# Causal mask of dilation 16 as a TensorE bias, first loads reordered, mixer B's reciprocals one job later

### Which function is being tuned?

```
proj = rmsnorm(x, gain) @ w_in                       # 1024 -> 3328
q_a, k_a, v_a, g_a, q_b, k_b, v_b, g_b = split(proj)
q, k = rope(rmsnorm(q)), rope(rmsnorm(k))            # per head of 64, both mixers
o_a = banded_attention(q_a, k_a, v_a, 127, sinks)    # causal, 8 heads, 2 kv heads
o_b = merge of banded_attention at dilation 1, 4, 16 # query t reads t - j*dil, j = 0..128, 8 heads
      merged: sum(p v over all three) / sum(p over all three)
out = x + concat(o_a * silu(g_a), o_b * silu(g_b)) @ w_out
```

### What was edited?

The masks of dilation 16 become biases of 0 and -1e30, which TensorE adds to the scores by a product with the unit matrix before the scores' own matmuls; those 48 jobs have no VectorE product. Mixer B's Ln and Exp of the reciprocal, and the divide behind them, stand one job later. In the first block ScalarE scales the last 8 of the 26 weight halves, VectorE takes two of the four copies of the turned x, ScalarE's queue issues two x tiles, two weight halves are loaded before the wait for x, and the loads of the tables and of x tiles 4 to 7 come later. The output weights are loaded in 8 pieces from the ninth token group on, in place of one load at the start of the attention.

```diff
 # project(): who scales the weights, who copies the turned x
+    def wait_scaled(e, h):
+        if h < NHV:                      # NHV = 18: halves scaled by VectorE
+            e.wait_ge(s_w, h + 1)
+        else:
+            e.wait_ge(s_wa, h - NHV + 1)
...
 # scalar
+        def scale_weights(h):
+            c0 = WCOLS[h // 2]
+            e.wait_ge(d_ws[h % NWS], 16 * (h // NWS + 1))
+            for x in range(4):
+                dc = 4 * (h % 2) + x
+                i = e.activation(out=w16[:, dc, c0:c0 + 256], in_=wst[h % NWS][:, x, :], func=AF.Identity,
+                                 scale=gain_sb[:, dc:dc + 1])
+            i.then_inc(s_wa, 1)
+        e.dma_start(out=ident_sb[:], in_=T["ident"]).then_inc(d_const, 16)
+        e.dma_start(out=gain_sb[:], in_=T["gain_pc"]).then_inc(d_const, 16)
+        for k in (2, 3):
+            load_x_tile(e, k)
         for j in range(4):
             squares(j)
             rms(j, j + 1)
-            if j >= 1:
-                keep_turned(j - 1)
-        keep_turned(3)
+        for j in (2, 3):
+            keep_turned(j)
...
+                if n == 0 and i >= 9:
+                    scale_weights(NHV + i - 9)
+            elif kind == "vb" and n == 0:
+                scale_weights(NHV + 4 + i)
 # vector
-        for j in range(4):
-            scale_x(j)
+        scale_x(0)
+        scale_x(1)
+        keep_turned(0)
+        scale_x(2)
+        keep_turned(1)
+        scale_x(3)
         for h in range(4):
             scale_weights(h)
-        weights_at = {0: (4, 5), 1: (6, 7), 3: (8, 9), 5: (10, 11), 6: (12, 13), 8: (14, 15), 9: (16, 17), 10: (18, 19),
-                      11: (20, 21), 12: (22, 23)}
+        weights_at = {0: (4, 5), 1: (6, 7), 3: (8, 9), 5: (10, 11), 6: (12, 13), 8: (14, 15), 9: (16, 17)}
 # gpsimd: weight loads
-        e.wait_ge(d_xt[1], 64)
         for h in range(10):
+            if h == 2:
+                e.wait_ge(d_xt[1], 64)
             load_weights(h)
 # sync: x tiles 0 and 1 only; tables of block 1 at chunk 6; x tiles 4 to 7 wait for TensorE
-        for k in range(4):
+        for k in range(2):
             load_x(k)
...
                 if n == 0 and 3 <= i < 7:
+                    e.wait_ge(s_pj, i + 1)
                     load_x(4 + i - 3)
 # attend(): tensor, scores(k)
+            biased = J.mask >= NMASK     # now NMASK = 4: the two masks of dilation 16 are biases
+            if biased:
+                e.wait_ge(d_mb, 48)
+                for h in range(2):
+                    e.matmul(st[:, h, :], lhsT=unit_sb[:], rhs=bias_sb[:, J.mask - NMASK, :], start=True,
+                             stop=True, skip_group_check=True)
...
-                                 rhs=queries(Qc[sl][p, :]), start=True, stop=True)
+                                 rhs=queries(Qc[sl][p, :]), start=not biased, stop=True, skip_group_check=True)
 # attend(): tensor, values(k)
-            e.wait_ge(s_mask, k + 1)
+            if J.mask < NMASK:
+                e.wait_ge(s_mask, by_factor(k))
+            else:
+                e.wait_ge(s_exp, k + 1)
 # attend(): scalar
-            g = ended(k, 1)
+            g = ended(k, 2)
             if g is not None and GROUPS_OUT[g].kind == "tok" and GROUPS_OUT[g].c >= 4:
                 reciprocal(g)
 # attend(): vector, mask(k); the divide of mixer B moves from ended(k, 2) to ended(k, 3)
+            if J.mask >= NMASK:
+                return
 # attend(): gpsimd, the output weights
-        P["stored"](e, NTB)
-        e.wait_ge(P["s_pj"], NG * NTB)
-        e.dma_start(out=wo16[:], in_=T["w_out"].rearrange("(c p) e -> p c e", p=128)).then_inc(d_wo, 16)
+            if f == 8:
+                P["stored"](e, NTB)
+                e.wait_ge(P["s_pj"], NG * NTB)
+            if 8 <= f < 16:
+                e.dma_start(out=wo16[:, f - 8, :], in_=wo_view[:, f - 8, :]).then_inc(d_wo, 16)
 # _consts()
+    bias = np.stack([(tiles[NMASK + i] - 1) * np.float32(1e30) for i in range(NBIAS)]).astype(bf)
```

More of the change, by code:

```diff
@@ L7 @@
 from contextlib import ExitStack
+import itertools
 from concourse.bass_utils import run_bass_kernel_spmd
@@ L36 @@
 WCOLS = [512, 0, 1792, 256, 1280, 2048, 1536, 2304, 2560, 768, 1024, 2816, 3072]
-NHW = 2 * len(WCOLS)
+NHV = 2 * WCOLS.index(C_GA)
 def wblock(col):
@@ L73, in build_nc @@
     masks = dt("masks", [NMASK, 128, 2, 512], BF16, "ExternalInput")
+    bias = dt("bias", [NBIAS, 128, 512], BF16, "ExternalInput")
     bones = dt("bones", [128, 128], BF16, "ExternalInput")
@@ L102, in build_nc @@
                                         rmat=rmat, ident=ident, QTs=QTs, KTs=KTs, GTs=GTs, VAs=VAs, VBs=VBs), PB)
-        A = attend(nc, sem, sems, dict(masks=masks, sinks_rep=sinks_rep, w_out=w_out, QTs=QTs, KTs=KTs, GTs=GTs,
+        A = attend(nc, sem, sems, dict(masks=masks, bias=bias, ident=ident, sinks_rep=sinks_rep, w_out=w_out, QTs=QTs, KTs=KTs, GTs=GTs,
                                        VAs=VAs, VBs=VBs, MTs=MTs), AB, P, d_wo)
@@ L183, in project @@
     d_vast, d_xsT = sem("d_vast"), sems("d_xsT", 2)
-    s_w = sem("s_w")
+    s_w, s_wa = sem("s_w"), sem("s_wa")
     s_ss, s_ln, s_rs, s_xs16 = sem("s_ss"), sem("s_lnss"), sem("s_rstd"), sem("s_xs16")
@@ L231, in wait_xsT, with load_x_tile @@
             e.wait_ge(d_xsT[n % 2], 64 * ((n + 1) // 2))
+    def load_x_tile(e, k):
+        xv = T["x"].rearrange("(n j a r) d -> n r a j d", j=NJJ, a=NA, r=NR)
+        for a in range(NA):
+            e.dma_start(out=xt[k % NXT][32 * a:32 * a + 32, :], in_=xv[k // 4][k % 4][a]).then_inc(d_xt[k % NXT], 16)
+    def wait_scaled(e, h):
[3 more added lines that the diff above has]
+            e.wait_ge(s_wa, h - NHV + 1)
     def stored(e, n):
@@ L249, in project_fm @@
             if n == 0:
-                e.wait_ge(s_w, 2 * wblock(col) + 2)
+                wait_scaled(e, 2 * wblock(col) + 1)
             for dc in range(8):
@@ L268, in project_vb @@
             if n == 0:
-                e.wait_ge(s_w, 2 * wblock(C_VB + 256) + 2)
+                wait_scaled(e, 2 * wblock(C_VB + 256) + 1)
             for dc in range(8):
@@ L447, in copy_va, with keep_turned @@
             e.tensor_copy(out=vast[:], in_=va_ps[:]).then_inc(s_va, 1)
-        for j in range(4):
-            scale_x(j)
+        def keep_turned(j):
+            e.wait_ge(s_tr, j + 1)
+            e.tensor_copy(out=xsT[0][:, :, j * 128:(j + 1) * 128], in_=tr_ps[j][:]).then_inc(s_x0, 1)
+        scale_x(0)
[4 more added lines that the diff above has]
+        scale_x(3)
         for h in range(4):
             scale_weights(h)
-        weights_at = {0: (4, 5), 1: (6, 7), 3: (8, 9), 5: (10, 11), 6: (12, 13), 8: (14, 15), 9: (16, 17), 10: (18, 19),
-                      11: (20, 21), 12: (22, 23)}
+        weights_at = {0: (4, 5), 1: (6, 7), 3: (8, 9), 5: (10, 11), 6: (12, 13), 8: (14, 15), 9: (16, 17)}
         for g, (n, kind, i) in enumerate(GROUPS):
@@ L461, in vector @@
                     scale_x(4 + i)
-                    if i < 2:
-                        scale_weights(24 + i)
             if after_chunk:
@@ L486, in load_weights @@
             if h >= NWS:
-                e.wait_ge(s_w, h - NWS + 1)
+                wait_scaled(e, h - NWS)
             e.dma_start(out=wst[h % NWS][:], in_=w_view[:, 4 * (h % 2):4 * (h % 2) + 4, c0:c0 + 256]).then_inc(d_ws[h % NWS], 16)
@@ L504, in to_token_order @@
                           in_=o16[k % NSO][:].rearrange("p (r a j) -> p r a j", a=NA, r=NR)).then_inc(s_kp, 1)
-        e.wait_ge(d_xt[1], 64)
         for h in range(10):
+            if h == 2:
+                e.wait_ge(d_xt[1], 64)
             load_weights(h)
-        weights_at = {0: (10, 11), 2: (12, 13), 4: (14, 15), 5: (16, 17), 7: (18, 19), 8: (20, 21), 9: (22, 23), 10: (24, 25)}
+        weights_at = {0: (10, 11), 2: (12, 13), 4: (14, 15), 5: (16, 17), 7: (18, 19), 8: (20, 21), 9: (22,), 10: (23,),
+                      11: (24,), 12: (25,)}
         for k in range(NTB * NQK):
@@ L522, in sync @@
     def sync(e, load_first_pair):
-        xv = T["x"].rearrange("(n j a r) d -> n r a j d", j=NJJ, a=NA, r=NR)
         vbv = T["VBs"].rearrange("(n j a r) m e -> n r a j m e", j=NJJ, a=NA, r=NR)
@@ L529, in load_x @@
                 e.wait_ge(s_xs16, k - NXT + 1)
-            for a in range(NA):
-                e.dma_start(out=xt[k % NXT][32 * a:32 * a + 32, :], in_=xv[k // 4][k % 4][a]).then_inc(d_xt[k % NXT], 16)
+            load_x_tile(e, k)
         def load_tables(n):
@@ L564, in turn_x @@
             e.dma_start_transpose(out=xsT[n % 2][:, :, j * 128:(j + 1) * 128], in_=xs16[k % 4][:]).then_inc(d_xsT[n % 2], 16)
-        for k in range(4):
+        for k in range(2):
             load_x(k)
-        for dst, src in ((gain_sb, "gain_pc"), (gv, "gvec"), (bones_sb, "bones"), (rmat_sb, "rmat"), (ident_sb, "ident")):
+        for dst, src in ((gv, "gvec"), (bones_sb, "bones"), (rmat_sb, "rmat")):
             e.dma_start(out=dst[:], in_=T[src]).then_inc(d_const, 16)
@@ L572, in sync @@
```

(30 more changed lines are left out.)

### What does the profiler show before the change?

One profiled execution on the slowest core, in us unless ns is written; L12 is line 12 of the kernel. 1 busy time (PEld: TensorE's weight loads), 2 busy tenths in 40 slices (PEclk: granted clock), 3 DMA queues, 4 the chain that ended last, 5 costly groups with the idle time before them and its releaser, 6 DMA issues.

```text
span 1068.5 us, 23645 instructions; the slowest of 8 cores (1045.6 to 1068.5 us)
## 1 busy us (share of the span) xinstructions
PE 829.0 (78%) x7456; PEld 446.6 (42%) x7456; DVE 696.2 (65%) x884; ACT 636.7 (60%) x952; POOL 359.3 (34%) x272
## 2 busy tenths in 40 slices
PE   1657789898998989899854567766677777898897
PEld 1213334343433334344433455554455555643343
DVE  1799384867859394958544677776667777853233
ACT  4562567667576677657674776667996767720000
POOL 1455154463726254545514432222441021110000
PEclk9988899999999999999976787778988878889999
DMA  8876855462636364253498863543877539049898
GB/s 201 231 192 175 180 119 148 90 167 66 162 86 143 106 128 124 60 145 77 112 178 196 197 160 93 134 106 82 175 183 186 148 111 213 4 121 306 276 301 256
DMA packets 178696, 163.94 MB, mean 153 GB/s; under 512 B 121232, under 2 KB 151952, under 8 KB 178064
## 3 DMA queue, kind: packets, MB, share of 16 engines
q1 hardware_dynamic: 156896, 117.33, 47.3%
q0 software_dynamic: 6320, 19.93, 6.9%
q10 hardware_dynamic: 15360, 25.18, 6.7%
HBM read 108.90 MB, written 48.23 MB: 147 GB/s over the span
## 4 chain that ended last, share of the span: by engine, by line
PE 36%; ACT 19%; issue 16%; DVE 14%; DMA 10%; SPq 2%; ACTq 2%; POOL 1%; DVEq 1%; POOLq 0%
PE pj_ps L252 16%; ACT Pb L848 9%; PE st_ps L1065 5%; DMA MTs<-Mx 5%; PE ol_ps L1065 5%; PE ol_ps L783 3%; DVE tot L904 3%; DMA wst<-w_in 3%; ACT junk L308 2%; PE st_ps L722 2%; ACT qc L329 2%; DVE tb L426 2%; ACT sq L325 2%; DVE w L395 2%; DMA mt<-MTs 2%
## 5 line engine op out<-in xcount | busy, mean ns | idle before, releaser
L252 PE MATMUL pj_ps<-xsT,w 128*128 128x512 bf16 x1344 | 313.6, 388 | 14.2 <-DVE w L395 5.3
L848 ACT ACTIVATE Pb<-st_ps 128x1024 bf16<-128x1024 f32 (+1 forms) x236 | 227.1, 1011 | 57.1 <-PE st_ps L722 56.1
L783 PE MATMUL ol_ps<-Pb,V 128*64 128x128 bf16 (+1 forms) x1616 | 170.0, 270 | 70.1 <-DVE M L914 47.6
L496 POOL TENSOR_TENSOR tc<-ta,tb 128x512 f32<-128x512 f32 x104 | 134.1, 1290 | 209.9 <-DVE tb L426 209.8
L252 PEld LDWEIGHTS pj_ps<-xsT,w 128*128 128x128 bf16 x1344 | 130.2, 99 | 176.2 <-issue 32.3
L884 DVE TENSOR_TENSOR Pb<-Pb,mask_b 128x1024 bf16<-128x1024 bf16 (+1 forms) x172 | 136.1, 806 | 62.2 <-ACT Pb L848 61.7
L783 PE MATMUL ol_ps<-Pb,ones_sb 128*64 128x128 bf16 (+1 forms) x1616 | 167.4, 266 | 3.5 <-issue 3.5
L722 PE MATMUL st_ps<-Qc,Kc 64*128 64x128 bf16 (+1 forms) x1616 | 115.0, 265 | 59.8 <-ACT Pb L848 58.6
L418 DVE SCALAR_TENSOR_TENSOR ta<-pj_ps,gv,cosb 128x512 f32<-128x512 f32 x104 | 76.9, 740 | 121.8 <-ACT qc L329 121.8
L783 PEld LDWEIGHTS ol_ps<-Pb,V 128*64 128x64 bf16 x1616 | 104.7, 129 | 112.3 <-issue 106.3
L433 DVE TENSOR_TENSOR o<-tc,rinv 128x512 bf16<-128x512 f32 x104 | 147.6, 1431 | 0.0
(11 more groups left out here) (51 smaller groups left out, 905.6 us busy)
## 6 DMA issues: line engine op xcount, KB each, us to landing
xt<-x SPq DMA_DIRECT2D x128, 128.0 KB, 3.7
x<-x SPq DMA_DIRECT2D x128, 128.0 KB, 6.4
out<-acc ACTq DMA_DIRECT2D x128, 128.0 KB, 5.8
wst<-w_in POOLq DMA_DIRECT2D x26, 512.0 KB, 5.9
QTs<-o SPq DMA_DIRECT2D x64, 128.0 KB, 3.7
GTs<-g ACTq DMA_DIRECT2D x64, 128.0 KB, 3.4
Qc<-QTs SPq DMA_DIRECT2D x16, 512.0 KB, 9.1
Gc<-GTs SPq DMA_DIRECT2D x16, 512.0 KB, 6.8
```

The costliest lines, as they stand in the source:

```text
L252: i = e.matmul(pj(g)[:], lhsT=w16[:, dc, col:col + 128], rhs=xsT[n % 2][:, dc, :], start=(dc == 0), stop=(dc == 7))
L496: e.tensor_tensor(out=tc[cs][:], in0=ta[cs][:], in1=tb[cs][:], op=ALU.add).then_inc(s_tc, 1)
L783: i = e.matmul(at(ol[p, t, :]), lhsT=ones_sb[:] if t else v[h], rhs=pb[:, h, col:col + width], start=begin, stop=J.last and col + width == ...
L848: e.activation(out=Pb[k % NP][:, :, J.col0:], in_=st_ps[k % 2][:, :, J.col0:], func=AF.Exp).then_inc(s_exp, 1)
```

### How long did it take before?

| | before |
|---|---|
| time, median of 3 runs | 1065.67 us (1063.89 to 1071.2) |
| time of the profiled execution | 1070.03 us |
| its span, slowest core | 1068.5 us |
| spans of the 8 cores | 1045.6 to 1068.5 us |
| TensorE matmuls busy | 829.0 us (78%) |
| VectorE busy | 696.2 us (65%) |
| ScalarE busy | 636.7 us (60%) |
| GpSimd busy | 359.3 us (34%) |
| mask products of mixer B (L884) | 172, 136.1 us |
| exponentials (L848) | 236, 227.1 us, idle before them 57.1 us |
| mean granted TensorE clock | 0.905 of full speed |

### Did it help?

The kernel now needs 4.4% less time.

The kernel after takes 1021.12 us (median of 4 runs), the kernel before beside it 1068.43 us: a ratio of 0.9558, 95% interval 0.9481 to 0.9635. The change makes the kernel 4.4% faster, about 47 us. The profiled execution of after has a time of 1017.04 us and a span of 1015.5 us on its slowest core.

The account below looks back on a forecast made before the run. The prediction took VectorE to bound the first block, ScalarE's wait for VectorE's sum to lengthen token groups, and TensorE to bound residue jobs. Terms of -14, -26, +8 and nothing gave -32 us, 1034 us, range 1010 to 1056 us.

Parts of the forecast that it names:

- the token groups: Mixer B: ScalarE's idle 2.05 us a group is partly filled one job later; 7.05 to 6.2 us, about 31 groups, -26 us.
- the start: First block, bound by VectorE: eight weight halves leave it (9 to 14 us), first two halves loaded ahead; -14 us.
- the bias: Residue jobs, bound by TensorE: two added matmuls in each of 48 jobs, fitting at the high clock; clock mixed, +8 us.
- the output weights: Attention: their later load was priced at nothing.
- the floor: Token group of mixer B: VectorE's work about 5.5 us, four TensorE jobs at the low clock 6.1 us; hence 6.2 us.
- The low clock: TensorE at 1.2 GHz: four jobs of a token group take 6.1 us; residue jobs start 1.54 us apart.

### Why the prediction came out inside its range

The forecast was 32 us less, 1034 us, with a range of 1010 to 1056 us. The measured time is 1021.12 us, 47 us less than the kernel before beside it. The direction and the main mechanism were right; the sizes of its terms were not, and that the sum came so near was in part luck: 26 us for the token groups, 14 us for the start, 8 us lost by the bias and nothing for the output weights stand against 37.5 us, a loss of 0.7 us, a gain of 3.4 us in the residue groups, and 9.5 us in mixer A of window 0.

**The main cause of the outcome** is the place of mixer B's reciprocal and divide in the programs of ScalarE and VectorE. Before, ScalarE reached its Ln about 2 us before VectorE had finished the sum it reads, and the exponentials behind it, ready to run, waited too; this cost 21.7 us in window 1 and 20.1 us in window 0. One job later there was an exponential to fill the time, and the hole became smaller too: in the earlier place the divide let GpSimd's next product start just ahead of a mask that the sum stood behind, and this mask took 1.63 us in place of 0.69. With Ln, Exp and divide one job later and nothing else changed the kernel took 1028.43 us against 1067.92 us (ratio 0.9585); with everything but this it took 1060.1 us (0.9905). How the gain splits between the Ln's place and the divide's was not measured.

**The token groups: right mechanism, the term too small.** The prediction took 7.05 us a group down to 6.2 us, 26 us in all; the token parts fell by 37.5 us. The step that failed is the floor: four TensorE jobs at the low clock, 6.1 us, and 5.5 us of VectorE. Neither held. The distance from Ln to Ln became 5.49 us in most groups, of which ScalarE works 5.0 us, on four exponentials and the Ln and Exp, and waits 0.48 us: what is left is nearly ScalarE's own work. VectorE is busy for 4.2 us of such a group; in before it was 5.2 us by the window of a group, 0.94 us of them the stretched mask. The low clock, which the prediction took as given, was not kept: in mixer B of window 1 the granted clock was 0.82 before and 0.97 after, and 1.00 in two groups read one by one, where it had been 0.76 in the same two and TensorE had stood idle for 1.9 us in each. The Trainium skill, "TensorE: Matmul & The Clock Gate", section "HAM oscillation — how this bites in real kernels", tells of a kernel whose waits for DMA between bursts of matmuls send the array back to the lower clock each time. The traces here go that way only in part: without the shift, with the bias matmuls in, one group had an idle gap of TensorE of 2.27 us and still a granted clock of 1.00, another group had 0.76. Both were 7.05 us long, so the clock didn't make the gain.

**The bias: the term too large, with the wrong sign in the residue groups as a whole.** The prediction counted 8 us lost, the clock being mixed. The residue groups fell by 3.4 us. Two effects lie in this number. The shift alone took the residue groups from 27.7 and 48.6 us to 22.6 and 45.8 us, as the last reciprocal of a unit no longer held up the first residue jobs of the next. Against the kernel after with VectorE's product in place of the bias, the bias costs 2.6 us there. About 2 us more are not accounted for. With the reciprocal at its old place it was otherwise: the kernel with all of the change but the shift took 70.8 us there, before 76.3, so the bias, or one of the load changes beside it, paid as long as the Ln waited. The prediction had said that at the high clock the bias fits into the distance of the jobs, and this came true. TensorE's timeline of the kernel after (start us, us, instructions):

```profile
797.92 0.61 PE L764 MATMUL st_ps<-bias_sb,unit_sb 128*128 128x512 bf16 x2
798.46 0.46 PE L773 MATMUL st_ps<-Qc,Kc 64*128 64x128 bf16 x8
...
799.42 0.60 PE L764 MATMUL st_ps<-bias_sb,unit_sb 128*128 128x512 bf16 x2
```

Bias and scores start 0.54 us apart, and the jobs 1.50 us; at the low clock without a bias they were 1.54 us apart. With the bias replaced by the product again the kernel took 1021.37 us, the same as with it. So the bias neither gained nor lost in the kernel as a whole.

**The start: wrong.** The prediction counted 14 us for eight weight halves taken from VectorE, which was busy for 25.00 of 25 us, and for two early loads. The first exponential of the attention came at 532.4 us before and 533.1 us after, and the start alone made the kernel 0.4% slower (ratio 1.0044, 1.0008 to 1.0079). The work left the full engine, but the halves were now loaded and scaled between ScalarE's other work, landed up to 6 us after ScalarE was ready, and gates then waited 7 us for the stores ahead of them. Before the change the second block had waited for SyncE's queue, where the transposes of x stand about 5 us apart between stores and loads, and not for VectorE. The Trainium skill, "Perfetto Trace Analysis", section "Identifying the Most-Contended Engine", advises to optimize the engine of the highest occupancy first. In this stretch that was VectorE, and the relief was worth nothing; the next section of that page, "Optimization Strategy", looks for gaps and for what blocks them, and this is what found the 2 us in front of the Ln.

**The output weights: a term left out.** The prediction priced the later load at nothing. Mixer A of window 0 fell from 64.8 to 55.3 us, and with the load put back it took 62.8 us. The 4 MB had landed 27.3 us after their issue, among the first units' keys, queries and values; the DMA share of the stretch was 0.88. That the bytes of the one competed with the other is the likely reason, not a measured one. About 3 us of it come back in mixer B, where the late load stands.

### What carries over to other kernels?

In an engine whose program is fixed, an instruction that waits for another engine holds all that is ready behind it. Look for the gap that repeats in each group, and ask whether one more independent instruction can stand ahead of it: here the shift by one job was worth 4%. Look also at what runs beside the instruction that is waited for: here a GpSimd product stretched a mask ahead of the sum. Take the floor of such a group from the engine that the hole is in, and don't keep a low TensorE clock as a constant when the change closes the hole that it was seen with. Moving work off a full engine gains only if what it is moved to has its data in time; price the new place's loads and queue as well.

### What was not expected of the hardware?

A VectorE mask (128x1024 bf16) that started while a GpSimd product ran didn't run beside it: at 855.99 us of before it took 1.63 us in place of 0.69 and ended 0.55 us after the product. VectorE's sum of 128x1024 floats, with one operand in PSUM, ran beside such a product in its usual 1.22 us. The place of an instruction among those of a third engine cost 0.94 us of a mask in a group of 7.05 us.

The granted clock rose while the hole was still there. In mixer B of window 1 it was 0.82 in before, 0.91 with everything but the shift, the bias matmuls among it, and 0.93 with the shift alone (slowest cores). With everything but the shift it rose where the biased residue jobs stand, to 1.00 from 0.80, and the stretch around them took 15.45 us in place of 16.76. The whole stage fell from 146.5 to 140.3 us, so this clock bought at most these few microseconds.

Half the rows of sixteen weight halves, 4.2 MB of 13.6 MB, could be left out of the start at a DMA share of 0.78 and 199 GB/s with no change of the time (ratio 1.0014, 0.9982 to 1.0046): in these stretches a high DMA share didn't mean that bytes were waited for. Mixer A's first units, at a share of 0.88, did gain 7.5 us from 4 MB moved away.
